# A decoder layer with streamed weights: every second feed forward tile issued by ScalarE on its own DMA queue

## The chip, the cores and the metric

The kernel runs on eight cores of one Trainium2 chip. Each core computes its share of one decoder layer and exchanges nothing with the others. The metric is the device time of the slowest core in microseconds (us). PE is TensorE's matmul side, PEld its weight load, DVE is VectorE, ACT is ScalarE, POOL is GpSimd, SP is SyncE, SPq is SyncE's sequencer as an issuer of DMAs.

## The reference

One layer (DEPTH = 1) of a decoder with 256 tokens and width 1024 in float32: native sparse attention, then a SwiGLU feed forward part, each with an RMS norm, a shift and scale from the conditioning vector c, and a gated residual. Cut to what matters:

```
c_act = silu(c)
sh_m, sc_m, g_m, sh_f, sc_f, g_f = split(c_act @ ada_w + ada_b, 6)
h = rms_norm(x, norm_mix_w) * (1 + sc_m) + sh_m
x = x + g_m * nsa_mixer(h, ...)
h = rms_norm(x, norm_ffn_w) * (1 + sc_f) + sh_f
x = x + g_f * ((silu(h @ ffn_w_gate) * (h @ ffn_w_up)) @ ffn_w_down)
```

The hidden width of the feed forward part is 2816. All weights are read once from HBM.

## The kernel before

A core owns 64 tokens (a quarter of the sequence) and half of the output columns; two cores share a token group. Everything it reads but x and a small table comes as one **stream** of 76 weight tiles, laid out in DRAM in the order of use, 128 partitions wide. A tile has 2048 floats in a partition (1 MB in all), or 1536 (0.75 MB), or 512 for the last ten. The list `PLAN` names them in order; `TILE_AT` gives a tile's number:

- 0 to 36: the modulation, projection, compression and output weights of the attention part, with `gm` (28 to 31), `w_out` (32 to 35) and the last `ffn_mod` (36) at the end
- 37 to 40 `gate0`, 41 to 44 `up0`, 45 and 46 `gf` (the gate of the second residual), 47 to 50 `gate1`, 51 to 54 `up1`: 2048 floats
- 55 to 58 `gate2`, 59 to 62 `up2`: 1536 floats
- 63 to 65 `down`: 2048 floats, 66 to 75 `down_end`: 512 floats

The tiles go through a ring of `NSLOT` = 14 places in SBUF. SP issues all 76 transfers in order (L293 to L303). Before tile n it waits until tile n - 14, which had the place, has been used: `mod_used` counts the tiles that VectorE reduces (`mix`, `ffn_mod`, `gm`, `gf`), `v_used` and `used` those that TensorE multiplies. Each place has its own semaphore `slot_in`, on which the user of the tile waits (`arrived` on TensorE, `modulate` on VectorE, L532). All orders are written out by hand, engine by engine.

In the feed forward stage TensorE runs three rounds of gate and up (`half_round`, four tiles each; its matmuls are recorded at L737, in `col_tiles`). A tile gives 8 matmul records. Between them stand the transposes of the activated values (`turn_act`, L981), and after up0 the rows of gf (`in_rows`, L912), for which VectorE must have reduced both gf tiles. After the third round come the down tiles, 88 matmul records into one bank; then VectorE adds the residual (L721, L722) and SP writes the result (L305).

ScalarE's own program, at the point of the change: the two copies of the attention output oT (L457, L459), the copy gm_b (L461) once TensorE has made gm's rows, the square of x2 (L465), four chunks of h2T (L470), and in each round the tanh of the gate (L485) once the round's gate tiles are used, with the copies of the transposed activations (L478) and gf_b (L490).

Of the kernel before, what the change touches and what calls it, by code (L numbers as in the profile page):

```python
# [51 lines left out]
NSLOT = 14  # L52
# [18 lines left out]
def stream_plan():  # L71

    plan = []

    for k in range(KD):
        plan += [("mix", k, 2048)]
        plan += [("ck", k // 2, 2048)] if k % 2 == 0 else []
        plan += [("v", k // 4, 2048)] if k % 4 == 0 else []
    plan += [("ffn_mod", n, 2048) for n in range(2)]
    plan += [("q", n, 2048) for n in range(4)]  # L80
    plan += [("cw1", 0, 2048), ("cw1", 1, 2048)]
    plan += [("gates", 0, KD * GATES)]
    plan += [("ffn_mod", n, 2048) for n in range(2, KD - 1)]
    plan += [("gm", n, 2048) for n in range(4)]
    plan += [("w_out", n, 2048) for n in range(4)]
    plan += [("ffn_mod", KD - 1, 2048)]
    for r, n in enumerate(ROUNDS):
        plan += [(f"gate{r}", j, 4 * n) for j in range(4)]
        plan += [(f"up{r}", j, 4 * n) for j in range(4)]
        plan += [("gf", j, 2048) for j in range(2)] if r == 0 else []  # L90
    plan += [("down", n, 2048) for n in range(NDOWN)] + [("down_end", n, 512) for n in range(NDOWN_END)]
    return plan


PLAN = stream_plan()
STREAM_AT = [sum(width for _, _, width in PLAN[:n]) for n in range(len(PLAN) + 1)]
PITCH = STREAM_AT[-1] + 64 - STREAM_AT[-1] % 128 + 128
TILE_AT = {(name, n): at for at, (name, n, _) in enumerate(PLAN)}


MODS = ("mix", "ffn_mod", "gm", "gf")
MOD_AT = {tile: at for at, tile in enumerate(tile for tile in TILE_AT if tile[0] in MODS)}
USED_AT = {tile: at for at, tile in enumerate(tile for tile in TILE_AT if tile[0] not in MODS + ("v",))}

# [9 lines left out]
def trunk_kernel(nc, dram):  # L114
    with ExitStack() as ctx:  # L115
        def sem(name):
            return ctx.enter_context(nc.semaphore(name))
# [17 lines left out]
        def sb(name, shape):  # L135
            return at(name, shape, region(sized(shape)))

        ring = sb("ring", [P, NSLOT, SLOT])
# [87 lines left out]
        slot_in = [sem(f"slot_in{i}") for i in range(NSLOT)]  # L226
        used, v_used, mod_used, out_ready, out_done = (sem(n) for n in ("used", "v_used", "mod_used", "out_ready", "out_done"))
# [36 lines left out]
        def done(name):  # L264

            return max(at_n for (n, _), at_n in USED_AT.items() if n == name) + 1
# [5 lines left out]
        for use, n in (("x", TT), ("k", TT * KH), ("q", STEPS), ("kc", 1), ("x2", 1)):  # L272
            first = max([w.stop for w in VAR.values()], default=0)
# [7 lines left out]

        DVE_CHUNKS, ACT_CHUNKS = (0, 1, 4, 5), (2, 3, 6, 7)

        block = ctx.enter_context(nc.Block())

        @block.sync
        def _(sp):
            for t in range(TT):
                sp.dma_start(x_nat[:, t, :], dram["x_nat"][t * P:(t + 1) * P, :]).then_inc(x_in[t], 16)  # L289
                if t == 0:  # L290
                    sp.dma_start(small[:], dram["small"]).then_inc(small_in, 16)
            for n, (name, j, width) in enumerate(PLAN):
                if n >= NSLOT:  # L293

                    before = PLAN[n - NSLOT][0:2]
                    if before[0] == "v":
                        sp.wait_ge(v_used, before[1] + 1)
                    elif before[0] in MODS:
                        sp.wait_ge(mod_used, MOD_AT[before] + 1)
                    else:  # L300
                        sp.wait_ge(used, USED_AT[before] + 1)
                at = STREAM_AT[n]
                sp.dma_start(ring[:, n % NSLOT, 0:width], dram["stream"][:, at:at + width]).then_inc(slot_in[n % NSLOT], 16)  # L303
            sp.wait_ge(out_ready, 1)
            sp.dma_start(dram["result"], out_sb[:]).then_inc(out_done, 16)  # L305
            sp.wait_ge(out_done, 16)
# [68 lines left out]
        @block.scalar  # L375
        def _(act):
            s = nc.scalar
            act.wait_ge(small_in, 16)
            s.activation(c_act[:], small[:, SMALL["c"]], ACT.Tanh, scale=0.5).then_inc(c_tanh, 1)

# [76 lines left out]
                    s.activation(oT[:, 0, :], bank[O_BANK[0]][:, 0:2 * P], ACT.Copy).then_inc(o_ready, 1)  # L457
            act.wait_ge(o_done, 2)
            s.activation(oT[:, 1, :], bank[O_BANK[1]][:, 0:2 * P], ACT.Copy).then_inc(o_ready, 1)  # L459
            act.wait_ge(gm_rows, 1)  # L460
            s.activation(gm_b[:], bank[4][:, :], ACT.Copy).then_inc(gm_ready, 1)  # L461


            act.wait_ge(x2_ready, 1)
# [9 lines left out]
            def take_act(r):  # L474
                act.wait_ge(act_turned, r + 1)
                n = ROUNDS[r]
                b0 = sum(ROUNDS[:r]) // P
                s.activation(actT[:, b0:b0 + n // P, :].rearrange("p b n -> p (b n)"), bank[ACT_BANK[r]][:, 0:n],  # L478
                             ACT.Copy).then_inc(actT_ready, 1)

            for r, n in enumerate(ROUNDS):
                act.wait_ge(used, done(f"gate{r}"))
                if r:
                    act.wait_ge(act_ready, r)
                s.activation(th[:, 0:n], bank[GATE_BANK[r]][:, 0:n], ACT.Tanh, scale=0.5).then_inc(th_ready, 1)  # L485
                if r:
                    take_act(r - 1)
                if r == 1:
                    act.wait_ge(gf_rows, 1)
                    s.activation(gf_b[:], bank[4][:, 0:2 * P], ACT.Copy).then_inc(gf_ready, 1)  # L490
# [613 lines left out]
```

## Time and profile before

| | |
|---|---|
| median of 3 runs | 221.31 us (221.02 to 221.45) |
| the profiled execution | 220.67 us |
| its span, slowest core (core 2) | 218.9 us |
| spans of the eight cores | 217.8 to 218.9 us |
| PE busy | 169.7 us (77%) |
| DVE busy | 103.3 us (47%) |
| ACT busy | 38.7 us (18%) |
| DMA | 70.33 MB, 321 GB/s over the span |

The profile is one execution. Its times count from the first instruction of a core, so the same event has a different time on each core. The span is the time from a core's first to its last instruction; the profiled execution's own time is 1.77 us longer. Busy times of engines overlap, so they don't add up to the span. A DMA's time to landing counts from its issue and holds the time it stood in the queue.

### The profile page before, as it was taken

To read this page: it belongs to the slowest core of one execution; us is meant where nothing else is said; L and a number is where in the kernel's file an instruction comes from. 1 tells how busy PE (TensorE), PEld (TensorE's weight loads), DVE (VectorE), ACT (ScalarE), POOL (GpSimd) and SP (SyncE) were. 2 spreads that over 40 slices of the span, in tenths; PEclk is the share of its full clock that TensorE was granted. 3 is DMA by queue.
4 is the path that set the end of the run, shared out by engine and by line. 5 is a ranking of instruction groups with operands and counts; after the bars stand their busy time and mean duration, and the time that the engine had idled before them with its cause. 6 is when DMAs were issued, how large, how long until landed. Compare 5 with 4: busy or idle time off the path is not lost.

```text
span 218.9 us, 2067 instructions; the slowest of 8 cores (217.8 to 218.9 us)
## 1 busy us (share of the span) xinstructions
PE 169.7 (77%) x745; PEld 74.6 (34%) x745; DVE 103.3 (47%) x228; ACT 38.7 (18%) x98; POOL 29.4 (13%) x52
## 2 busy tenths in 40 slices
PE   0679599999989388796756956996398786887794
PEld 0233244444424087343334323331222112323341
DVE  0681947294797947469989963004701001101001
ACT  3320000000070104164876022010002000100000
POOL 7480000049705020000000001000000000000000
PEclk9999999999999969559699995898678888888887
DMA  7999999999999999999999999999999999999970
GB/s 201 259 307 337 344 341 332 343 346 337 346 331 341 335 345 338 334 334 313 338 341 350 334 331 338 337 343 332 338 358 338 335 324 339 318 341 324 315 276 34
DMA packets 11531, 70.33 MB, mean 321 GB/s; under 512 B 1280, under 2 KB 1664, under 8 KB 4224
## 3 DMA queue, kind: packets, MB, share of 16 engines
q1 hardware_dynamic: 11520, 70.19, 95.8%
q8 instruction: 6, 0.10, 0.2%
q14 instruction: 5, 0.04, 0.0%
HBM read 70.05 MB, written 0.13 MB: 321 GB/s over the span
## 4 chain that ended last, share of the span: by engine, by line
DMA 45%; PE 21%; issue 21%; SPq 9%; DVE 2%; ACT 0%; POOLq 0%; POOL 0%; DVEq 0%
DMA ring<-stream 45%; PE bank L737 9%; SPq L303 8%; PE bank L761 7%; PE bank L835 2%; DVE ring L532 1%; PE bank L857 1%; PE bank L959 1%; PE bank L845 0%; PE bank L755 0%; SPq L289 0%; POOLq L115 0%; DVE hT L552 0%; POOL root L347 0%; DVE xn_own L695 0%
## 5 line engine op out<-in xcount | busy, mean ns | idle before, releaser
L532 DVE CUSTOM_DVE_ANT_0 ring<-ring,c_all,small 128x1024 f32<-128x1024 f32 x44 | 55.7, 1304 | 33.5 <-DMA ring<-stream 33.2
L737 PE MATMUL bank<-ring,h2T 128*64 128x512 f32 (+1 forms) x192 | 50.1, 665 | 8.2 <-DMA ring<-stream 7.4
L761 PE MATMUL bank<-ring,hT 128*128 128x512 f32 x96 | 42.4, 592 | 0.0
L737 PEld LDWEIGHTS bank<-ring,h2T 128*64 128x64 f32 x192 | 14.9, 157 | 40.8 <-issue 20.4
L761 PEld LDWEIGHTS bank<-ring,hT 128*128 128x128 f32 x96 | 17.7, 190 | 19.6 <-issue 19.6
L347 POOL TENSOR_TENSOR root<-var,minus_half 128x2 f32<-128x2 f32 (+4 forms) x5 | 6.4, 1277 | 71.3 <-DVE var L693 43.6
L737 PE MATMUL bank<-ring,actT 128*64 128x256 f32 x88 | 12.9, 445 | 1.6 <-DMA ring<-stream 1.6
L879 PE MATMUL bank<-kT,qz 128*128 128x512 f32 x16 | 12.6, 912 | 0.9 <-DVE negmax L645 0.9
L367 POOL TENSOR_SCALAR bias<-dist,small 128x256 f32<-128x256 f32 x8 | 8.6, 1077 | 30.4 <-PE bank L755 30.4
L710 DVE SCALAR_TENSOR_TENSOR sg<-th,bank 128x512 f32<-128x512 f32 (+1 forms) x3 | 1.9, 642 | 20.6 <-ACT th L485 20.6
L715 DVE SCALAR_TENSOR_TENSOR act_f<-sg,bank 128x512 f32<-128x512 f32 (+1 forms) x3 | 1.9, 643 | 19.8 <-PE bank L737 19.8
L485 ACT ACTIVATE th<-bank 128x512 f32<-128x512 f32 (+1 forms) x3 | 1.7, 561 | 52.3 <-PE bank L737 52.3
L426 ACT ACTIVATE prob<-prob,negmax 128x256 f32<-128x256 f32 x16 | 8.0, 500 | 10.8 <-DVE negmax L645 10.8
L395 ACT ACTIVATE kcv<-bank 128x1024 f32<-128x1024 f32 x2 | 1.9, 1024 | 44.7 <-PE bank L761 44.7
L744 PE MATMUL bank<-c_diag,ones 128*128 128x512 f32 x4 | 3.8, 1094 | 7.5 <-DVE c_diag L513 7.5
L737 PEld LDWEIGHTS bank<-ring,actT 128*64 128x64 f32 x88 | 6.3, 153 | 7.9 <-DMA ring<-stream 5.3
L835 PE MATMUL bank<-ring,blocks 128*64 128x128 f32 x64 | 5.4, 347 | 4.3 <-DMA ring<-stream 4.3
L737 PE MATMUL bank<-ring,hT 128*64 128x512 f32 x32 | 7.7, 605 | 1.0 <-DMA ring<-stream 1.0
L585 DVE TENSOR_TENSOR blocks<-bank,small 64x512 f32<-64x512 f32 (+1 forms) x8 | 7.8, 979 | 1.5 <-PE bank L811 1.4
L890 PE MATMUL bank<-ident,prob 128*128 128x128 f32 x32 | 5.4, 296 | 3.5 <-ACT pt L439 3.4
L645 DVE CUSTOM_DVE_ANT_0 prob<-bank,bias 128x256 f32<-128x256 f32 x16 | 6.2, 422 | 3.5 <-PE bank L879 3.4
L721 DVE TENSOR_TENSOR mixed<-bank,gf_b 128x256 f32<-128x256 f32 x1 | 0.4, 425 | 15.2 <-PE bank L737 15.2
(164 smaller groups left out, 155.0 us busy)
## 6 DMA issues: line engine op xcount, KB each, us to landing
ring<-stream SPq DMA_DIRECT2D x57, 1024.0 KB, 29.2
ring<-stream SPq DMA_DIRECT2D x8, 768.0 KB, 31.3
ring<-stream SPq DMA_DIRECT2D x10, 256.0 KB, 20.3
x_nat<-x_nat SPq DMA_DIRECT2D x2, 512.0 KB, 4.8
ring<-stream SPq DMA_DIRECT2D x1, 192.0 KB, 28.1
result<-out_sb SPq DMA_DIRECT2D x1, 128.0 KB, 1.7
small<-small SPq DMA_DIRECT2D x1, 121.0 KB, 3.7
```

The lines of the kernel that those rows point to most:

```text
L303: sp.dma_start(ring[:, n % NSLOT, 0:width], dram["stream"][:, at:at + width]).then_inc(slot_in[n % NSLOT], 16)
L347: g.tensor_tensor(root[0:parts, w], var[0:parts, w], minus_half[0:parts, 0:w.stop - w.start], ALU.pow).then_inc(root_ready, 1)
L367: g.tensor_scalar(bias[:, m, :], dist[:], slope, None, ALU.mult)
L426: s.activation(prob[:, m % 4, br, :], prob[:, m % 4, br, :], ACT.Exp, bias=negmax[:, m, br:br + 1], scale=-1.0, accum_out=den[:, m, br:br ...
L532: ins = v.tensor_tensor_reduce(part, part, c_all[:], 1.0, small[:, bias_at + a:bias_at + a + 1], ALU.mult, ALU.add, out[:, a:a + 1])
L585: last = v.tensor_tensor(dst, src, spread(spread(pos, 1, count), 1, G), ALU.add)
L645: v.tensor_tensor_reduce(prob[:, m % 4, br, :], bank[S_BANK[m % 2]][:, br * SEQ:(br + 1) * SEQ], bias[:, m, :], 1.0, HUGE, ALU.add, ALU.mi ...
L737: ins = t.matmul(out[TQ * ct:TQ * ct + TQ, 0:n], lhs, rhs[:, ct * n:(ct + 1) * n], start=first, stop=last)
L761: last = t.matmul(bank[banks[tt]][:, :], hT[:, k, tt * P:(tt + 1) * P], w, start=(k == 0), stop=(k == KD - 1))
L835: ins = t.matmul(bank[5][TQ * kv:TQ * kv + TQ, 0:P], blocks[:, kv, l, :], w1[kv][:, l * P:(l + 1) * P], start=(l == 0), stop=(l == STRIDE ...
L879: t.matmul(bank[S_BANK[m % 2]][:, :], qz[:, hp, i, :], kT[:, i // 2].rearrange("p b n -> p (b n)"), start=True, stop=True).then_inc(s_read ...
L890: last = t.transpose(bank[PT_BANK[m % 2]][:, to:to + P], prob[:, m % 4, br, kt * P:(kt + 1) * P], ident[:])
```

## The change

A range `SECOND_QUEUE` names every second tile from 37 to 61, 13 tiles. SP leaves them out. ScalarE issues them, with a helper `fetch(first, last)`, at these points of its program: tiles 37 to 45 after the second oT copy, 47 and 49 after gm_b, and before each round's wait for its gate tiles those of the range whose places that round's gate tiles or earlier ones held: 51 and 53 ahead of round 0, 55 to 61 ahead of round 1, none ahead of round 2. The wait for the ring place is now a helper, `place_free(engine, n)`, used by both. Places, semaphores, sizes and the users of the tiles stay.

```diff
+SECOND_QUEUE = range(TILE_AT["gate0", 0], TILE_AT["down", 0], 2)
...
+        def place_free(engine, n):
+
+            if n >= NSLOT:
+                held = PLAN[n - NSLOT][0:2]
+                if held[0] == "v":
+                    engine.wait_ge(v_used, held[1] + 1)
+                elif held[0] in MODS:
+                    engine.wait_ge(mod_used, MOD_AT[held] + 1)
+                else:
+                    engine.wait_ge(used, USED_AT[held] + 1)
...
             for n, (name, j, width) in enumerate(PLAN):
-                if n >= NSLOT:
...
-                at = STREAM_AT[n]
-                sp.dma_start(ring[:, n % NSLOT, 0:width], dram["stream"][:, at:at + width]).then_inc(slot_in[n % NSLOT], 16)
+                if n in SECOND_QUEUE:
+                    continue
+                place_free(sp, n)
+                sp.dma_start(ring[:, n % NSLOT, 0:width], dram["stream"][:, STREAM_AT[n]:STREAM_AT[n] + width]).then_inc(
+                    slot_in[n % NSLOT], 16)
...
+            def fetch(first, last):
+
+                for n in SECOND_QUEUE:
+                    if first <= n <= last:
+                        place_free(act, n)
+                        act.dma_start(ring[:, n % NSLOT, 0:PLAN[n][2]], dram["stream"][:, STREAM_AT[n]:STREAM_AT[n] + PLAN[n][2]]).then_inc(
+                            slot_in[n % NSLOT], 16)
...
             act.wait_ge(o_done, 2)
             s.activation(oT[:, 1, :], bank[O_BANK[1]][:, 0:2 * P], ACT.Copy).then_inc(o_ready, 1)
+            after_gm, after_w_out = NSLOT + TILE_AT["gm", 3], NSLOT + TILE_AT["w_out", 3]
+            fetch(0, after_gm)
             act.wait_ge(gm_rows, 1)
             s.activation(gm_b[:], bank[4][:, :], ACT.Copy).then_inc(gm_ready, 1)
+            fetch(after_gm + 1, after_w_out)
...
+            fetched = after_w_out
             for r, n in enumerate(ROUNDS):
+                fetch(fetched + 1, NSLOT + TILE_AT[f"gate{r}", 3])
+                fetched = NSLOT + TILE_AT[f"gate{r}", 3]
                 act.wait_ge(used, done(f"gate{r}"))
```

## Rows read from the trace of the kernel before

**Rows 1.** The page, parts 2 and 3: DMA by slice, and the bulk queue.

```profile
DMA  7999999999999999999999999999999999999970
GB/s 201 259 307 337 344 341 332 343 346 337 346 331 341 335 345 338 334 334 313 338 341 350 334 331 338 337 343 332 338 358 338 335 324 339 318 341 324 315 276 34
...
q1 hardware_dynamic: 11520, 70.19, 95.8%
```

**Rows 2.** Windows of core 2: stretch, length, busy by engine, PEclk, DMA share, GB/s.

```profile
122.00:198.00 76.00, 59.20 (x252) 19.78 (x248) 17.71 (x34) 5.76 (x13) 0.55 (x1) 0.82 1.00 337
180.00:190.00 10.00, 7.37 (x34) 2.27 (x32) 0.69 (x1) 0.00 (x0) 0.00 (x0) 0.81 1.01 324
```

**Rows 3.** Timeline of core 2, TensorE: start, length, work, [idle before, releaser]; the stage.

```profile
135.02 16.54 PE L737 MATMUL bank<-ring,h2T 128*64 128x512 f32 x64 [0.60 <-DVE h2T L700]
156.62 1.12 PE L912 MATMUL bank<-ident,gf_rep 128*64 128x128 f32 x8 [5.05 <-DVE gf_rep L706]
...
172.03 2.33 PE L737 MATMUL bank<-ring,h2T 128*64 128x512 f32 x8 [0.76 <-DMA ring<-stream]
...
181.61 1.81 PE L737 MATMUL bank<-ring,h2T 128*64 128x384 f32 x8 [1.22 <-DMA ring<-stream]
```

**Rows 4.** The chain that ended last, core 2, near its end: start, length, what.

```profile
196.39 16.69 DMA ring<-stream
```

**Rows 5.** Timeline of core 2, TensorE: from the third round to the end.

```profile
186.58 3.67 PE L737 MATMUL bank<-ring,h2T 128*64 128x384 f32 x16 [0.71 <-DMA ring<-stream]
...
198.22 1.80 PE L737 MATMUL bank<-ring,h2T 128*64 128x384 f32 x8 [0.51 <-DMA ring<-stream]
...
201.29 2.33 PE L737 MATMUL bank<-ring,actT 128*64 128x256 f32 x16
...
207.30 5.58 PE L737 MATMUL bank<-ring,actT 128*64 128x256 f32 x40 [0.73 <-DMA ring<-stream]
213.12 2.64 PE L737 MATMUL bank<-ring,actT 128*64 128x256 f32 x16 [0.24 <-DMA ring<-stream]
```

**Rows 6.** All 76 stream issues of core 2: ns min/median/max, and landing times.

```profile
L303 SPq DMA_DIRECT2D ring<-stream x76: 327/666/8366, 2.1 to 203.9; - x76
...
DMA to landing us min/median/max: 8.9/29.0/38.0
```

**Rows 7.** Timeline of core 2, ScalarE: second oT copy, square of x2.

```profile
121.32 0.38 ACT L459 ACTIVATE oT<-bank 128x256 f32<-128x256 f32 x1 [2.67 <-PE bank L905]
...
130.75 0.63 ACT L465 ACTIVATE xn_own<-x 128x512 f32<-128x512 f32 x1 [2.64 <-DVE x L691]
```

**Rows 8.** Core 2, line 303 in 86.9 to 89: the issue of tile 36.

```profile
L303 SPq DMA_DIRECT2D ring<-stream x1: 2870/2870/2870, 86.9 to 86.9; - x1
...
DMA to landing us min/median/max: 35.2/35.2/35.2
```

**Rows 9.** Core 2: first DMA issue, and GB/s in 40 slices of 0 to 3.

```profile
0.80 0.36 SPq L289 DMA_DIRECT2D x_nat<-x_nat  x1
```

```profile
GB/s 0 0 0 0 0 0 0 0 0 0 0 0 0 0 0 0 0 0 0 0 0 0 0 109 328 0 0 164 328 55 0 0 273 328 55 382 328 273 382 382
```

**Rows 10.** Core 3: its second oT copy, and its issue of tile 36.

```profile
124.95 0.39 ACT L459 ACTIVATE oT<-bank 128x256 f32<-128x256 f32 x1 [4.31 <-PE bank L905]
...
L303 SPq DMA_DIRECT2D ring<-stream x1: 2292/2292/2292, 88.0 to 88.0; - x1
...
DMA to landing us min/median/max: 34.1/34.1/34.1
```

**Rows 11.** Timeline of core 3, TensorE: tile 62, and the last matmuls.

```profile
197.39 1.80 PE L737 MATMUL bank<-ring,h2T 128*64 128x384 f32 x8 [0.85 <-DMA ring<-stream]
...
212.52 2.66 PE L737 MATMUL bank<-ring,actT 128*64 128x256 f32 x16 [0.41 <-DMA ring<-stream]
```

**Rows 12.** Spans and granted clocks: core 3.

```profile
core 3: 218.4 us, clock 0.869
```

More of the change, by code:

```diff
@@ L292, in _ @@
             for n, (name, j, width) in enumerate(PLAN):
-                if n >= NSLOT:
[L295 to L301, printed above, removed]
-                at = STREAM_AT[n]
-                sp.dma_start(ring[:, n % NSLOT, 0:width], dram["stream"][:, at:at + width]).then_inc(slot_in[n % NSLOT], 16)
+                if n in SECOND_QUEUE:
[3 more added lines that the diff above has]
+                    slot_in[n % NSLOT], 16)
             sp.wait_ge(out_ready, 1)
```

## The prediction

> **What bounds the kernel now.** I read the page first: in its slice lines the DMA line stands at 9 from the second slice to the third last, and one queue, q1, carries 70.19 MB and takes 95.8% of the sixteen engines' time [rows 1]. The windows put numbers to that: from 122 to 198 us, the whole feed forward stage but its end, the DMA share is 1.00 at 337 GB/s, while TensorE is busy 59.2 of 76 us [rows 2]. So the stage is bound by the weight stream. A tile of 1 MB takes about 3.1 us of it (1.049 MB at 337 GB/s), TensorE needs 2.33 us for one (x8 in the row at 172.03) and waits for the next [rows 3].
>
> The chain of waits ends in a DMA piece of 16.69 us and the last 16 matmuls after it [rows 4, 5]. The number that decides this case is not in the chain, though: how long TensorE needs for what is left once up2 is done. The timeline shows it [rows 5]: the last up2 tile (number 62) is started at 198.22, then activation, transposes, and at 201.29 the first down tile. The down product is 88 matmuls; 40 of them took 5.58 us, 0.14 us each, so 12.3 us unbroken. It could have ended at 213.6 and ended at 215.8 (213.12 + 2.64), since the last small tiles land only then. The tail of TensorE has 2.2 us of slack, no more.
>
> **What the change removes.** SP no longer issues 13 of its 76 tiles (37, 39, ... 61). An issue costs SP 0.33 us at the least, 0.67 in the median and up to 8.4 where its queue is full, but a tile lands 29 us after its issue in the median and never under 8.9 [rows 6]. The queue is always full: removing issue time is worth 0. Also worth 0 is a deeper backlog, as the DMA share is 1.00 already.
>
> **What it adds on ScalarE.** 13 issues of 0.33 to 0.67 us (4 to 9 us in all) and 13 place waits. ScalarE is busy 5.76 us of those 76 [rows 2]. The places it waits for are freed before the event its next old instruction waits for: the first five by VectorE's modulations, 47 and 49 by w_out, 51 to 53 by gate0, 55 to 61 by up0, gf and the first gate1 tile, which precede the end of gate1. Nearest to harm is tile 49's issue ahead of the square of x2, at 130.75 [rows 7]; if a full 0.67 us is added there, TensorE starts the stage at 135.7 instead of 135.0 [rows 3]. It then works 16.5 us on eight tiles and sits idle 5.05 us before gf [rows 3], so even 3 us here cost nothing. Behind a blocked ScalarE stand gm_b, the square, four h2T chunks and the tanh of each round; the same idle time and the waits of about 1 us before tiles cover them. Sum: 0.
>
> **What it moves: the order of arrival.** This is the term that counts. Number 37 used to be issued as soon as SP found its place free, long before its turn. Now ScalarE reaches its first fetch only after the second oT copy: on core 2 at 121.32 + 0.38 = 121.7 [rows 7]. Number 36, the last tile ahead, lands there at 86.9 + 35.2 = 122.1 (its issue plus its time to landing) [rows 8]. A first packet starts about 0.95 us after its issue (x_nat issued at 0.80, first bytes in the slice 1.73 to 1.80) [rows 9]. So 37 begins at 122.7, and for 0.6 us SP's queue has the engines alone and serves 38. On core 3 it is 124.95 + 0.39 + 0.95 = 126.3 against 88.0 + 34.1 = 122.1: SP leads by 4.2 us [rows 10]. These two cores are the least and the most of the eight. (I take the landing, which is that of the slowest engine, as this is the engine that sets every landing.)
>
> Neither how two full queues share the engines nor what that does to the rate is in this trace. The ends for the sharing: strictly by time of issue, when the old order is nearly kept and the cost is 0; and SP's queue first as long as it has anything, when 61 lands only once SP can issue nothing more, that is after number 74, near the end of the stream: up to 17 us more. I take equal turns by packet, as the records are packets of one row each and neither queue has a claim in them. The Trainium skill, page "DMA: Bandwidth & Descriptors", section "Queues, rings and completion order", says that each DMA engine round-robins between queue rows by packet; no run here shows it yet, and the sum by it is the one taken.
>
> With equal turns the rest follows from counting. After 36, SP's even tiles 38 to 62 and ScalarE's odd ones 37 to 61 are nine of 8 KB rows and four of 6 KB rows each. The streams are equally long, so the lead SP starts with it still has at the end: when 61 lands, SP has served all to 62 and that lead's worth of 63. Neither queue runs dry: the last place that ScalarE waits for, that of the first gate1 tile, is free some 3 us after this tile lands (160 to 164), and 61 has its turn thirty us later. Total bytes are the same, so 61 lands at the old landing of 62 plus the lead. TensorE waits for 62 and starts on it at 198.22 on core 2 [rows 5] and at 197.39 on core 3 [rows 11]; these stand for its landing.
>
> Inside the stage pairs arrive together: every 6.2 us two tiles, for which TensorE needs 4.7, with transposes now and then. Each round starts some 3 to 7 us later, but no delay adds up. gf0 lands late too, and VectorE's 5 us for gf end with the landing of 47.
>
> **The tail.** After 61: two tiles (16 matmuls, 3.67 us), then 1.27 us to the first down matmul (198.22 + 1.80 = 200.02, to 201.29), then 12.3 us [rows 5].
> Core 3: 197.4 + 4.2 + 3.67 + 1.27 + 12.3 = 218.8, against 212.52 + 2.66 = 215.2 before: +3.6 [rows 11].
> Core 2: 198.2 + 0.6 + 3.67 + 1.27 + 12.3 = 216.0, against 215.8: +0.3.
> In short, lead + 1.83 us for a second tile after the last landing, less 2.2 us of slack. Core 3's span becomes 218.4 + 3.6 = 222.0 [rows 12] and is then the slowest, 3.1 us above today's 218.9 of core 2 (which becomes 219.2). The profiled execution has 220.67 us (1.77 around its span), giving 223.8; the median of the runs is 221.31, 0.6 higher, giving 224.4. I forecast 224.0.
>
> **Rivals.**
> 1. *Served by time of issue* (same). Then 37 comes behind 38, 40, 42, at about 134.5, just before TensorE's start at 135.0 [rows 3]; by tile 61 the order is the old one and the end stays at 215.8: 221.2. For: hardware with one common order would do this. Against: nothing in the trace. Chance 0.18.
> 2. *A better rate with two queues* (faster). It speaks for it that two queues could fill gaps of one; against, that the DMA share leaves none. Slices vary between 313 and 358 GB/s [rows 1]. The tail needs g percent of 76 us to pay for 3 us: the change is faster only above a rate gain of some 4.5%, or at any gain from 0.5% on if rival 1's order holds. At 358 for 337 GB/s, 6%, 61 lands 4.5 us earlier: about 219.9. Chance 0.12. In a sentence of its own: the Trainium skill, same page, section "Issuing engines are not separate DMA queues", says that issuing from several engines saves only the sequencer's issue time; by that the rate is unchanged, as the share of 1.00 suggests.
> 3. *The odd tiles fall further behind than the first lead* (slower by more): each further 1 MB tile that SP serves before 61 costs 3.1 us, so one gives 227, two 230. It decides from the point where ScalarE's queue runs dry or gets smaller turns. Chance 0.10.
> 4. *The change doesn't act*: there is no case for it in the code; every odd tile is issued by ScalarE.
>
> **How the numbers follow.** Forecast (222 to 226) 0.60, rival 1 0.18, rival 2 0.12, rival 3 0.10. A rate changed by 2% (324 GB/s in one stretch, 337 in the whole stage, differ by twice that [rows 2]) moves the forecast by 1.5 us. The range of 8 in 10 runs from 220.6 into rival 1's side up to 227.0 for the start of rival 3. A measurement can tell about 0.2%, 0.44 us. Faster by that: rival 2 and a little of rival 1, 0.13. Same: the rest of rival 1 and cores whose leads come out small, 0.19. Slower: 0.68.
>
> **What would show it.** In the profile after: two queues with bulk transfers, q1 with about 58 MB and another with about 12.6 MB (nine tiles of 1.05 and four of 0.79 MB); DMA share still 1.00 at 330 to 345 GB/s. ScalarE's first DMA lands within 10 us of its issue, its later ones after 30 or more. TensorE's waits within a round come before odd tiles and last 1.2 to 1.6 us, every second tile has none. The first down matmul starts at 206 or so on the slow cores, and the 88 matmuls then run in one piece: the last DMA is no more what ended last. The core with the smallest lead gains or loses least. Wrong in the sharing, if 37 lands after 40 and 42. Wrong in the rate, if the stream ends before 213 or after 217. Wrong in the slack, if the 88 matmuls take less than 12 us, as they would at a higher granted clock than the 0.81 of these windows [rows 2].

## The result, and the profile after

The changed kernel takes 228.97 us in the median (227.33 to 230.11, four runs), the kernel before 221.24 (221.02 to 221.45, four runs): a ratio of 1.0346, 95% interval 1.0305 to 1.0386. Forecast were 224.0 us in a range of 220.6 to 227.0. The direction was right; the loss is 7.7 us instead of 2.8, and the time lies outside the range. Some executions of these programs are disturbed on one die; ratios here leave those runs out, so that a ratio may not be that of the medians beside it.

The page of the changed kernel, its slowest core (3), parts 2, 3 and 6, in answer to [rows 1] and [rows 6]:

```profile
DMA  5999999999999999999999679999999999999910
GB/s 143 294 320 340 340 333 320 343 342 346 333 349 335 340 345 335 339 330 338 325 353 336 223 215 300 303 343 343 342 349 320 339 337 329 348 329 333 332 40 23
...
q1 hardware_dynamic: 9648, 57.60, 75.3%
q10 hardware_dynamic: 1872, 12.58, 16.9%
...
ring<-stream ACTq DMA_DIRECT2D x9, 1024.0 KB, 30.4
```

A second bulk queue, q10, carries the 13 tiles. Two things are new: the stream is all but over in the last slice but one (DMA share 1 where it was 7); and on this core it has a hole at 223 and 215 GB/s.

The spans (in answer to [rows 12]) show that the cores differ now, by up to 6.7 us, where they differed by 1.1:

```profile
core 1: 226.0 us, clock 0.843
...
core 3: 228.2 us, clock 0.793
...
core 5: 221.5 us, clock 0.905
```

Core 1 shows the common case. Its ScalarE timeline (start, length), in answer to [rows 10]:

```profile
124.47 0.38 ACT L473 ACTIVATE oT<-bank 128x256 f32<-128x256 f32 x1 [4.31 <-PE bank L925]
124.48 2.59 ACTq L390 DMA_DIRECT2D ring<-stream  x5
```

Tile 37 is issued at 124.5. The DMA queues of the same core, in the windows 124.4 to 128.5, 128.5 to 131.5 and 131 to 200 (packets, MB, share of the engines):

```profile
q1 hardware_dynamic: 192, 1.42, 99.1%
...
q10 hardware_dynamic: 62, 0.51, 56.5%
q1 hardware_dynamic: 62, 0.47, 46.5%
...
q1 hardware_dynamic: 1722, 11.49, 50.0%
q10 hardware_dynamic: 1720, 11.65, 49.3%
```

For 4.1 us after the issue q10 has not one packet; then both have 62, and 1722 to 1720 from 131 to 200 us. So the turns are equal from the first packet on; what is late is the first packet, at 128.6. By then SP's 38 is through and 40 all but through: SP's lead, counted from the landing of 36 at 123.0, is 5.5 us. The Trainium skill (page "DMA: Bandwidth & Descriptors", section "Queues, rings and completion order") says that a DMA engine takes turns between the queue rows by packet; the trace agrees. Tile 37 lands 11.6 us after its issue, at 136.1, behind 40 and 42.

TensorE's timeline of core 1, third round to the end, in answer to [rows 5] and [rows 11]:

```profile
193.88 3.38 PE L757 MATMUL bank<-ring,h2T 128*64 128x384 f32 x16 [1.35 <-DMA ring<-stream]
197.19 0.75 PE L1001 MATMUL bank<-ident,act_f 128*128 128x128 f32 x4
200.06 3.38 PE L757 MATMUL bank<-ring,h2T 128*64 128x384 f32 x16 [2.12 <-DMA ring<-stream]
205.07 4.69 PE L757 MATMUL bank<-ring,h2T 128*64 128x384 f32 x16 [1.63 <-DMA ring<-stream]
210.48 0.62 PE L1001 MATMUL bank<-ident,act_f 128*128 128x128 f32 x3 [0.72 <-DVE act_f L735]
211.02 11.78 PE L757 MATMUL bank<-ring,actT 128*64 128x256 f32 x88
```

The same core before:

```profile
198.15 1.81 PE L737 MATMUL bank<-ring,h2T 128*64 128x384 f32 x8 [0.61 <-DMA ring<-stream]
...
212.86 2.70 PE L737 MATMUL bank<-ring,actT 128*64 128x256 f32 x16 [0.20 <-DMA ring<-stream]
```

In the changed kernel the work comes in pairs (x16), with a wait ahead of each. TensorE starts on tile 61 when it lands, at 205.1; it started on tile 62 at 198.15 before. Then two tiles, the transposes and the 88 matmuls in one piece, with no wait for a transfer, to 222.8: 7.2 us later than before (215.6), and the span is 7.3 us longer (226.0 for 218.7). That is the predicted chain with a longer lead.

How much a core loses also depends on the clock granted in this tail. On core 1 it was 0.81. On core 5 it was 1.00, the same 88 matmuls took 9.72 us, and with tile 61 landing at 204.6 its span is only 221.5 (timeline, then the window of the tail):

```profile
208.64 9.72 PE L757 MATMUL bank<-ring,actT 128*64 128x256 f32 x88
...
208.60:218.40 9.80, 9.75 (x89) 6.23 (x88) 0.00 (x0) 0.49 (x1) 0.00 (x0) 1.00 0.38 126
```

Core 3 has a late tile 61 as well, and the hole. ScalarE there:

```profile
130.94 0.38 ACT L473 ACTIVATE oT<-bank 128x256 f32<-128x256 f32 x1 [3.16 <-PE bank L925]
```

Three windows of core 3 (PE, PEld, DVE, ACT, POOL busy, PEclk, DMA share, GB/s):

```profile
121.00:128.00 7.00, 5.19 (x32) 3.23 (x34) 6.32 (x17) 5.51 (x15) 0.00 (x0) 0.81 0.79 268
128.00:135.00 7.00, 7.00 (x34) 2.74 (x34) 6.89 (x12) 0.38 (x1) 0.00 (x0) 0.81 0.76 236
135.00:145.00 10.00, 6.26 (x38) 2.87 (x35) 4.18 (x9) 1.32 (x3) 0.55 (x1) 0.81 0.97 286
```

Its tail, from TensorE's timeline:

```profile
213.22 11.78 PE L757 MATMUL bank<-ring,actT 128*64 128x256 f32 x88
```

TensorE worked at a lower granted clock here (0.73 from 60 to 110 us, for 0.80 on core 1), the attention stage ended later, and the oT copy came at 130.9, 6 us after that in [rows 10]. SP's queue had nothing but 38, 40 and 42 by then and ran out: DMA shares of 0.79 and 0.76.

### The profile page after: what moved, and what is told of

It is laid out like the page before. It is cut to its first block, busy times and chain, and to the rows that moved or that the text cites. A ratio compares the mean times of both kernels' runs of the same rounds, so it can differ in the third digit from the quotient of the medians.

```text
span 228.2 us, 2067 instructions; the slowest of 8 cores (221.5 to 228.2 us)
## 1 busy us (share of the span) xinstructions
PE 185.1 (81%) x745; PEld 83.2 (36%) x745; DVE 102.2 (45%) x228; ACT 38.8 (17%) x98; POOL 28.8 (13%) x52
## 4 chain that ended last, share of the span: by engine, by line
PE 40%; DMA 36%; DVE 16%; issue 3%; ACT 2%; SPq 1%; POOL 0%; ACTq 0%; DVEq 0%
DMA ring<-stream 36%; PE bank L781 19%; PE bank L757 10%; DVE ring L552 9%; DVE blocks L605 3%; PE bank L899 3%; PE bank L855 3%; DVE prob L665 1%; ACT prob L440 1%; PE bank L877 1%; PE bank L775 1%; PE bank L948 1%; SPq L308 1%; DVE k_nat L611 1%; PE bank L865 1%
## 5 line engine op out<-in xcount | busy, mean ns | idle before, releaser
L757 PE MATMUL bank<-ring,h2T 128*64 128x512 f32 (+1 forms) x192 | 51.9, 701 | 5.9 <-DMA ring<-stream 5.3
L781 PE MATMUL bank<-ring,hT 128*128 128x512 f32 x96 | 49.8, 678 | 0.0
L757 PEld LDWEIGHTS bank<-ring,h2T 128*64 128x64 f32 x192 | 16.5, 167 | 38.8 <-issue 28.5
L781 PEld LDWEIGHTS bank<-ring,hT 128*128 128x128 f32 x96 | 20.3, 218 | 23.8 <-issue 23.5
L899 PE MATMUL bank<-kT,qz 128*128 128x512 f32 x16 | 13.4, 961 | 0.4 <-DVE negmax L665 0.4
L757 PE MATMUL bank<-ring,actT 128*64 128x256 f32 x88 | 11.8, 438 | 0.0
L757 PE MATMUL bank<-ring,hT 128*64 128x512 f32 x32 | 9.1, 708 | 0.0
L757 PE MATMUL bank<-ring,oT 128*64 128x512 f32 x32 | 8.8, 702 | 0.0
L757 PEld LDWEIGHTS bank<-ring,actT 128*64 128x64 f32 x88 | 7.1, 157 | 4.3 <-issue 0.2
L910 PE MATMUL bank<-ident,prob 128*128 128x128 f32 x32 | 6.2, 328 | 2.3 <-ACT pt L453 2.2
```

Source lines behind the costliest of these rows:

```text
L757: ins = t.matmul(out[TQ * ct:TQ * ct + TQ, 0:n], lhs, rhs[:, ct * n:(ct + 1) * n], start=first, stop=last)
L781: last = t.matmul(bank[banks[tt]][:, :], hT[:, k, tt * P:(tt + 1) * P], w, start=(k == 0), stop=(k == KD - 1))
L899: t.matmul(bank[S_BANK[m % 2]][:, :], qz[:, hp, i, :], kT[:, i // 2].rearrange("p b n -> p (b n)"), start=True, stop=True).then_inc(s_read ...
L910: last = t.transpose(bank[PT_BANK[m % 2]][:, to:to + P], prob[:, m % 4, br, kt * P:(kt + 1) * P], ident[:])
```

## The experiments

The theory: the loss is the **order of arrival**. SP's queue starts ahead of ScalarE's, equal turns keep that lead, tile 61 comes late by it, and TensorE's unbroken tail pays. The rivals: two queues cost something by themselves (rate, ScalarE's waits), or the stream itself ends late.

**One queue in the new order.** The kernel before, with SP issuing in the order in which the changed kernel's tiles land:

```diff
-            for n, (name, j, width) in enumerate(PLAN):
+            order = list(range(37)) + [38, 40]
+            for n in range(42, 63, 2):
+                order += [n, n - 5]
+            order += [63, 59, 64, 61] + list(range(65, len(PLAN)))
...
+            for n in order:
+                name, j, width = PLAN[n]
```

> One queue, SP's alone, but in the order in which the tiles land in the changed kernel: 36, 38, 40, 42, 37, 44, 39, ... 62, 57, 63, 59, 64, 61, 65. Theory (order of landing alone): 61 lands where 64 did, near 204, and the time is 226 to 228 us. Rival (the second queue itself): about 221.5, since nothing is issued by ScalarE.

226.96 us, ratio 1.0268 (1.0230 to 1.0306). No DMA is ScalarE's, and most of the loss is there. TensorE's timeline of its slowest core, 5:

```profile
204.12 4.70 PE L743 MATMUL bank<-ring,h2T 128*64 128x384 f32 x16 [2.11 <-DMA ring<-stream]
209.53 0.62 PE L987 MATMUL bank<-ident,act_f 128*128 128x128 f32 x3 [0.71 <-DVE act_f L721]
210.07 11.78 PE L743 MATMUL bank<-ring,actT 128*64 128x256 f32 x88
```

The same picture as above: 61 at 204.1, then the tail in one piece. Some 2 us to the changed kernel are left. An order on one queue fixes the lead, where with two queues it depends on when ScalarE gets to its issues; that this makes the 2 us is not shown.

**Two queues without the lead.** The changed kernel, with the first three fetches in the attention loop:

```diff
             for m in range(STEPS + LAG):
+                if m == 5:
+                    fetch(37, 37)
+                if m == STEPS:
+                    fetch(39, 41)
...
-            fetch(0, after_gm)
+            fetch(43, after_gm)
```

> Both queues as in the change, but ScalarE issues 37 in the loop over the attention steps at step 5, 39 and 41 at step 8, 43 and 45 after the second oT copy. Theory: ScalarE's queue is now the one that is ahead, so the last up2 tile to land is 62 at its old time near 198, the down product has its slack again, and the time is that of the kernel before, 221 to 222 us. Rival (two queues cost by themselves): 226 us or more, as 13 tiles still go the second way.

221.81 us, ratio 1.0035 (1.0009 to 1.0061): nine tenths of the loss are gone, with all 13 tiles still on q10. The rival that two queues cost by themselves falls. Core 1, whose down tiles wait for their transfers again:

```profile
202.29 1.95 PE L761 MATMUL bank<-ring,actT 128*64 128x256 f32 x16 [0.29 <-DMA ring<-stream]
205.10 1.95 PE L761 MATMUL bank<-ring,actT 128*64 128x256 f32 x16 [0.86 <-DMA ring<-stream]
208.11 7.71 PE L761 MATMUL bank<-ring,actT 128*64 128x256 f32 x56 [1.06 <-DMA ring<-stream]
```

**A shorter second queue.** `SECOND_QUEUE` ends ahead of gate2, nine tiles:

```diff
-SECOND_QUEUE = range(TILE_AT["gate0", 0], TILE_AT["down", 0], 2)
+SECOND_QUEUE = range(TILE_AT["gate0", 0], TILE_AT["gate2", 0], 2)
```

> The second queue carries only tiles 37 to 53 (nine); the third round's tiles 55 to 61 are SP's again. Theory: 53 lands some 7 us late, but up2's last tile is 62 again, on SP's queue behind 61, at its old 198; TensorE catches up in the third round: 221 to 223 us. Rival (cost per tile on the second queue): nine thirteenths of the loss stay, 226.5 us.

222.59 us, ratio 1.0046 (1.0013 to 1.0078). The lead builds up as in the changed kernel (37 lands at 135.2 on core 1) but 62 is the last up2 tile again, at 196.4: an order that is repaired before the tail costs about 1 us, not 7.7.

**One tile moved.** The changed kernel with 37 alone fetched early:

```diff
             for m in range(STEPS + LAG):
+                if m == 5:
+                    fetch(37, 37)
...
-            fetch(0, after_gm)
+            fetch(39, after_gm)
```

> The changed kernel with one of its 13 fetches moved: tile 37 is issued in the attention loop at step 5, some 16 us earlier; 39 and all later ones stay. Theory (the lead is counted in tiles that SP's queue has served more): ScalarE's stream is one 1 MB tile shorter when the lead builds up, so 61 lands some 3 us earlier, and the time is 225.5 to 226.5 us, between the changed kernel and the early one. Rival (what counts is only that a first transfer has opened the queue): 221.8, as the early one. Rival (no effect of the order): 229.

222.11 us, ratio 1.0048 (1.0009 to 1.0087), not 226. The number fits the rival that a queue once opened stays prompt, but the trace doesn't: on core 1 ScalarE issued 39 at 123.53, and the window from 119.5 to 127.2 shows no q10 packet (its first comes at 127.3). ScalarE's timeline, and the DMA queues of that window:

```profile
123.53 3.55 ACTq L390 DMA_DIRECT2D ring<-stream  x4
```

```profile
q1 hardware_dynamic: 357, 2.59, 100.2%
```

The wait (3.7 us here) is paid again when the queue restarts. What I had miscounted is the lead: moving one tile ahead takes it out of ScalarE's stream, and it goes through before the start, so that 36 lands later. On core 1 that is at 124.7, the lead at the first packet is 2.6 us instead of 5.5, and ScalarE's stream is shorter by one tile, 3.1 us. By that count next to no lead is left; 61 lands 1.4 us behind 62 and starts at 198.52.

```profile
198.52 3.38 PE L759 MATMUL bank<-ring,h2T 128*64 128x384 f32 x16 [1.20 <-DMA ring<-stream]
```

**Later instead of earlier.** The changed kernel with the first fetches behind the gm_b copy:

```diff
-            fetch(0, after_gm)
             act.wait_ge(gm_rows, 1)
             s.activation(gm_b[:], bank[4][:, :], ACT.Copy).then_inc(gm_ready, 1)
-            fetch(after_gm + 1, after_w_out)
+            fetch(0, after_w_out)
```

> The changed kernel with ScalarE's first five fetches after the gm_b copy, some 6 us later. Theory: SP's queue runs dry (42 is the last it can issue before ScalarE's tiles are used), the engines idle for about 3 us, and 61 lands later by the full shift or nearly: 232 to 235 us, so 3 to 6 above the changed kernel. Rival (lateness is not what counts): as the changed kernel, 229.

230.82 us in the median of all four runs; without those that ratios leave out it is 229.73 and 230.65, 9.1 and 10.0 above the kernel before on its chip (220.68). That is 1 to 2 more than the changed kernel's 7.7, less than the 3 to 6 expected. The hole didn't come on core 1, since 44 and 46 were issued in time, at 123.5 and 125.7. And the lead has a ceiling: SP gets the places of 52 and later only when TensorE has used 38, which needs 37. SP issued 52 only at 148.4, and the window 146 to 158 shows q10 catching up:

```profile
q10 hardware_dynamic: 312, 2.22, 54.4%
q1 hardware_dynamic: 234, 1.77, 43.1%
```

**The tail.** Two kernels leave out part of the down product of the changed kernel. The first left out one column half of it:

```diff
-                    last = col_tiles(bank[7], actT[:, c // 2, (c % 2) * TQ:(c % 2 + 1) * TQ], w[:, kk * 512:(kk + 1) * 512],
-                                     c == 0, c == 2 * NFB - 1)
+                    for ct in range(2 if c in (0, 2 * NFB - 1) else 1):
+                        last = t.matmul(bank[7][TQ * ct:TQ * ct + TQ, 0:256], actT[:, c // 2, (c % 2) * TQ:(c % 2 + 1) * TQ],
+                                        w[:, kk * 512 + ct * 256:kk * 512 + (ct + 1) * 256], start=c == 0, stop=c == 2 * NFB - 1)
```

> The changed kernel with 40 of the 88 matmul records of the down product left out (the second half of its columns is multiplied only for the first and the last block). All transfers stay. Theory (the loss is paid in TensorE's unbroken tail after tile 61): the tail shrinks from 11.8 to 6.4 us, and the time falls by nearly all of it, to 223.5 us, still above the kernel before. Rival (the stream itself ends late): the last tile's landing sets the end and the time stays near 228.

229.4 us, ratio 1.0351 (1.0274 to 1.0428). The 6.4 us expected for the tail didn't come, so this run says nothing on what the tail's length does: 48 records take the time of 88. The two column halves had run beside each other.

```profile
209.88 11.78 PE L1027 MATMUL bank<-ring,actT 128*64 128x256 f32 x48
```

The second left out every second block:

```diff
+                    if (c % 2 == 1) if c < 12 else (c % 2 == 0):
+                        c += 1
+                        continue
...
```

> The changed kernel with every second of the down product's 22 blocks left out (44 of 88 matmul records), and all transfers kept. The half tail kernel left out the matmuls of one column half and its tail stayed at 11.78 us, since the two halves run beside each other; leaving out whole blocks must shorten it. Theory (the loss is paid in TensorE's tail): first down matmul still at 211 on a typical core, tail 5.9 us, end near 217, time 223 to 224 us. Rival (the tail's length doesn't set the end): 229.

223.46 us, ratio 1.0084 (1.0051 to 1.0117), and the changed kernel beside it on the same chip:

> The changed kernel once more, beside the short tail kernel on the same chip: 229 us, 6 above the short tail.

229.25 us, ratio 1.0338 (1.0281 to 1.0396). A tail shorter by 5.8 us brings 5.8 us, with every transfer kept, so the stream's end doesn't set the time. Core 2 of the short tail kernel, and of the changed kernel beside it:

```profile
206.65 4.49 PE L757 MATMUL bank<-ring,h2T 128*64 128x384 f32 x16 [2.35 <-DMA ring<-stream]
211.86 0.62 PE L1001 MATMUL bank<-ident,act_f 128*128 128x128 f32 x3 [0.72 <-DVE act_f L735]
212.40 6.01 PE L757 MATMUL bank<-ring,actT 128*64 128x256 f32 x44
```

```profile
206.54 4.69 PE L757 MATMUL bank<-ring,h2T 128*64 128x384 f32 x16 [1.93 <-DMA ring<-stream]
...
212.50 11.79 PE L757 MATMUL bank<-ring,actT 128*64 128x256 f32 x88
```

**How late the first packet is.** A program of DMAs alone:

```diff
+            for c, (n, width) in enumerate(CASES):
+                for place in range(n):
+                    sp.dma_start(ring[:, place, 0:width], dram["stream"][:, at:at + width]).then_inc(slot_in[place], 16)
...
+                act.wait_ge(slot_in[0], 16 * (c + 1))
+                act.dma_start(ring[:, NSLOT - 1, 0:2048], dram["stream"][:, 2048 * (60 + c % 2):2048 * (61 + c % 2)]).then_inc(act_in, 16)
```

> The layer is left out; only DMAs are issued. Twelve cases one after the other: SP issues n tiles at once (1, 2, 3, 4, 6, 9 of 1 MB; 4, 8, 12 of 256 KB; then 2, 4, 9 of 1 MB again), and when the first has landed ScalarE issues one tile of 1 MB on its queue. Measured: how long its first packet takes to start. Idle engines: about 1 us. Theory A (an engine first works off what it has already taken from SP's queue, a fixed amount): 1 us with nothing behind, rising to about 4 us, and the same for 3, 4, 6 and 9 tiles; with 256 KB tiles the same time or the same number of packets. Theory B (served in order of issue): it rises by 3.1 us with each tile behind, to 25 us for 9. Theory C (equal turns at once): 1 us in all cases.

From the packets' own start times, core 4: us from ScalarE's issue to its first packet, and SP's data packets that started between. The last three cases repeat earlier ones.

```
SP's tiles   behind the first   first packet   SP's data packets until then
1 x 1 MB     0                  1.00           0
2 x 1 MB     1                  2.11           83
3 x 1 MB     2                  3.46           180
4 x 1 MB     3                  3.43           180
6 x 1 MB     5                  3.47           176
9 x 1 MB     8                  3.60           179
4 x 256 KB   3                  1.18           179
8 x 256 KB   7                  4.03           506
12 x 256 KB  11                 3.75           662
2 x 1 MB     1                  0.99           50
4 x 1 MB     3                  3.87           174
9 x 1 MB     8                  3.75           167
```

The times are those of theory A: 1.0 us with idle engines, 3.4 to 3.9 on core 4 (4.3 to 5.2 on core 1) as soon as two tiles of 1 MB or more are behind, whatever their number. B and C are out. Until the first packet SP's queue moves 1.4 to 1.5 MB of the large tiles and 1.0 to 1.4 MB of the small ones, in three to four times as many packets, so the amount is one of time or bytes and not of packets. With idle engines the first packet took 1.0 to 1.9 us over the eight cores.

In the changed kernel it was 3.8 to 4.1 us on the six cores whose queue held out, 1.0 and 1.6 on the two whose queue had run dry. When the changed kernel was run again, no queue ran dry, and it was 3.7 to 4.3 on all eight.

**Holding SP back.** The changed kernel, SP waiting for the oT copy ahead of 38:

```diff
+                if n == TILE_AT["gate0", 1]:
+                    sp.wait_ge(o_ready, 2)
                 place_free(sp, n)
```

> SP waits, ahead of tile 38, for the second oT copy, the event after which ScalarE issues 37. The engines then run dry for a few us after tile 36, but no queue starts ahead of the other. Theory (the cost is the lead of SP's queue at the start, kept by equal turns, paid in TensorE's unbroken tail): on a core whose oT copy is at 124.5, tile 37 begins about 1 us after its issue instead of 4, the stream ends 3 us later than before (near 218), 61 lands near 202 instead of 205, and the kernel takes about 224 to 225 us, so 3 to 4 less than the changed kernel although its DMA engines idle more. Rival (two queues cost by themselves, in rate or in ScalarE's waits): idle time comes on top, 229 us or more.

228.05 us, ratio 1.0297 (1.0245 to 1.0349), 3 to 4 us above what was expected. The lead is gone (61 lands at 202.5 on core 1, 62 after it at 205.0), but the stream lost more than its idle time. Windows of core 1:

```profile
124.00:127.00 3.00, 3.00 (x14) 1.20 (x14) 2.96 (x6) 0.38 (x1) 0.00 (x0) 0.94 0.00 0
127.00:131.00 4.00, 4.00 (x26) 1.71 (x24) 3.07 (x8) 0.00 (x0) 0.00 (x0) 0.88 0.91 283
131.00:135.00 4.00, 2.70 (x18) 0.92 (x14) 1.15 (x2) 0.60 (x1) 0.00 (x0) 0.81 0.96 270
135.00:140.00 5.00, 1.96 (x8) 1.31 (x10) 1.86 (x7) 1.72 (x6) 0.55 (x1) 0.69 0.99 298
```

After the hole the engines are busy at only 270 to 300 GB/s, for some 13 us: (338 - 283) x 4 + (338 - 270) x 4 + (338 - 298) x 5, over 338, is 2.0 us, of which some 0.4 are still idle time (share 0.91). The hole was also longer than thought: on core 1 the first packet came 2.4 us after the issue, though the engines were idle. To tell whether that is the two queues' doing, the same hole was made with one queue:

```diff
+                if n == TILE_AT["gate0", 0]:
+                    sp.wait_ge(o_ready, 2)
                 at = STREAM_AT[n]
```

> One queue, SP's; SP only waits for the second oT copy ahead of tile 37, the next in order. The engines run dry after tile 36. Theory: an idle stretch of 3 to 4 us, and after it a slow restart (in the held kernel 270 to 300 GB/s for some 10 us, about 2 us more) also with a single queue: the stream ends 5 to 7 us late, 226 to 227.5 us. Rival (the slow stretch came from two queues): only the idle stretch, 224 to 224.5 us.

Ratio 1.0306 (1.0229 to 1.0383); the profiled execution took 228.4 us, about 1 above the 226 to 227.5 expected and far from the rival's 224.5. Core 1 again:

```profile
127.00:131.00 4.00, 4.00 (x32) 1.79 (x30) 3.25 (x8) 0.00 (x0) 0.00 (x0) 1.00 0.74 248
131.00:135.00 4.00, 1.97 (x14) 0.52 (x10) 1.39 (x2) 1.06 (x2) 0.00 (x0) 1.00 0.95 268
135.00:140.00 5.00, 2.69 (x10) 1.65 (x12) 1.74 (x6) 1.55 (x6) 0.55 (x1) 0.50 0.99 287
```

The same restart with one queue: it needs no second queue. It is not the same on every core. Core 0 of this execution first moved more than usual, and was slow only after that:

```profile
127.00:131.00 4.00, 4.00 (x32) 1.74 (x28) 2.68 (x6) 0.60 (x1) 0.00 (x0) 1.00 1.00 418
131.00:135.00 4.00, 0.67 (x4) 0.30 (x2) 1.67 (x4) 0.72 (x2) 0.55 (x1) 0.94 1.00 291
```

## Why the prediction was right and wrong

**What bounds the kernel, and the tail's slack: right but for the tail's length.** The slack was there (2.2 us on core 2, 2.0 on core 1), and the short tail kernel shows that the tail sets the end. The 88 matmuls took 11.8 us, under the 12 that the prediction named as a sign of being wrong in the slack; on core 1 that is worth 0.5 us. On cores 4 and 5, at a clock of 1.00, they took 9.72.

**What the change removes, what it adds on ScalarE: right, 0.** With 13 tiles on the second queue and no lead the kernel is within 0.35% of the one before.

**Equal turns, no loss of rate: right. A kept lead: nearly.** On core 1 it was 1722 to 1720 packets, and 336 GB/s for 337 in [rows 2]. Rival 2 is out. The Trainium skill (page "DMA: Bandwidth & Descriptors", section "Issuing engines are not separate DMA queues") says that issuing from several engines only saves sequencer time; the rate agrees, but the 7.7 us lost show that the order of arrival changes too. Rival 1 (time of issue) is out: on core 3 tile 61 was issued at 174.9, ahead of 62 at 177.3, and landed at 208.5, 12 us behind it. One of my own tests was badly put: "wrong in the sharing, if 37 lands after 40 and 42". It did land after them, by a late start and not by unequal turns. The lead was not kept to the end exactly. On the six cores without a hole it was 4.8 to 6.4 us at q10's first packet, and 61 landed 6.5 to 8.2 us after the old landing of 62: 0.1 to 3.2 us more. What adds this is open.

**The step that failed** is "a first packet starts about 0.95 us after its issue". The row for it [rows 9] was read at the very start, with idle engines. I gave the sharing two ends and this term none, though no row had an issue on a second queue beside a busy first one. Measured it is 3.8 to 4.1 us, some 3 us more lead on every core whose queue holds out. Rival 3 named the price (one 1 MB tile more, 227) but put its cause in a dry or slighted queue.

The sum for core 1 with the measured terms: 198.15 + 6.9 (lead at the landing) + 4.7 (two tiles, for 3.67) + 1.25 + 11.8 = 222.8, against 215.6. The prediction's own rule gives this core a lead of 3.1 us, so 3.1 + 1.83 - 2.0 (this core's slack) = 2.9 us. Measured are 7.2. Of the 4.3 us between, 2.4 are the lead at the first packet (5.5 for 3.1), 1.4 what the lead had grown by at the landing, and 1.0 the two tiles, ahead of which TensorE had waited 1.6 and 2.1 us; 0.5 go off for the tail. So the failed step is the largest part and not all of it.

**Not in the sum: when ScalarE gets to its first fetch.** I took it from one execution, 121.7 to 125.3. On cores 2 and 3 of the profiled execution, where the attention stage ran at a lower granted clock, it is at 131, SP's queue runs dry and the stream has a hole. Core 3 is then the slowest, with 228.2 us for 226.0 on core 1; core 2, as late, has 226.1. So lateness can cost some 2 us and doesn't always. The loss doesn't need it: the changed kernel run again took 229.49 us in its profiled execution, with every oT copy between 121.3 and 125.4. Nor does such lateness cost anything where ScalarE's queue has been fed ahead of it: in the kernel with three early fetches cores 2 to 5 had the copy at 128.2 to 130.4 and spans of 216.9 to 219.9. No experiment moved this moment alone.

## What to carry to other kernels

Two queues on the same engines added no bandwidth here; they changed the order of arrival, and a head start of one queue stayed as long as both had work. When a transfer is moved to another engine, ask when that engine reaches the issue in its slowest execution, add the start of a queue beside a busy one (4 us here, not the 1 us read with idle engines), and count the lead in tiles: what matters is whether the last tile ahead of the longest unbroken work is among the late ones. The slack of that work, here 2.2 us, is all that there is to spend.

## What was not expected of the hardware

- A queue that starts beside a busy one waited 3.4 to 5.2 us for its first packet, whether two tiles of 1 MB or eight were behind the first, and again at a restart; with idle engines it was 1.0 to 1.9 us in the program of DMAs alone and up to 2.6 after the hole of the held kernel. Why the wait is of this size, and whether the 1.0 to 1.5 MB moved in it had been taken on before, is not shown.
- After a hole the stream of core 1 needed some 13 us to come back to its rate (268 to 298 GB/s at a DMA share of 0.95 to 1.0), with one queue as with two; core 0 moved 418 and 399 GB/s in the first 4 us and was slow after them. The start of the kernel looks alike: 259 and 307 GB/s in the third and fourth slice of [rows 1]. The cause stays open.
- Two matmuls of the form 128*64, one for each half of the output columns, ran beside each other: 48 records, nearly all of one half, took the same 11.78 us as 88 of both, while 44 of both took 6.01.
